# Tokens by phase in each chunk: one layout change across the mixer of a decoder layer

**Trace summary.** One profiled execution on the slowest core, in us unless ns is written; L12 is line 12 of the kernel. 1 busy time (PEld: TensorE's weight loads), 2 busy tenths in 40 slices (PEclk: granted clock), 3 DMA queues, 4 the chain that ended last, 5 costly groups with the idle time before them and its releaser, 6 DMA issues.

```text
span 1500.5 us, 21254 instructions; the slowest of 8 cores (1494.6 to 1500.5 us)
## 1 busy us (share of the span) xinstructions
PE 1273.2 (85%) x7944; PEld 701.7 (47%) x7944; DVE 759.2 (51%) x1150; ACT 430.2 (29%) x714; POOL 123.0 (8%) x112
## 2 busy tenths in 40 slices
PE   1348998999987789989977658899999997999994
PEld 0333333444534455444432234355557883444783
DVE  0472666231299952688479959622223643221234
ACT  1453666102312245336600024011114113111003
POOL 1000000000100000245300000000000000000100
PEclk9967999756999999999998979899999999999997
DMA  8984004620248588211250053535325375562552
GB/s 187 206 153 67 1 0 71 123 44 0 43 118 195 169 198 173 40 29 29 56 85 0 1 99 99 128 47 79 57 29 78 51 141 126 77 92 28 78 78 113
DMA packets 116331, 127.14 MB, mean 85 GB/s; under 512 B 35782, under 2 KB 96838, under 8 KB 116199
## 3 DMA queue, kind: packets, MB, share of 16 engines
q0 software_dynamic: 70640, 67.64, 30.9%
q1 hardware_dynamic: 45591, 58.14, 12.8%
HBM read 171.20 MB, written 23.65 MB: 130 GB/s over the span
## 4 chain that ended last, share of the span: by engine, by line
PE 65%; DVE 14%; issue 10%; DMA 4%; ACT 4%; POOL 1%; DVEq 0%; ACTq 0%; POOLq 0%; SPq 0%
PE ps L339 15%; PE ps L620 11%; PE ps L626 11%; PE ps L642 8%; PE ps L427 4%; PE ps L443 4%; DMA ADA<-w_ada 3%; DVE ps L1029 3%; DVE GP L951 3%; PE ps L467 2%; PE ps L468 2%; PE ps L587 2%; ACT sqj L799 1%; POOL NB L1213 1%; PE ps L389 1%
## 5 line engine op out<-in xcount | busy, mean ns | idle before, releaser
L339 PE MATMUL ps<-hT,WH 128*128 128x512 bf16 (+1 forms) x1280 | 250.1, 353 | 22.3 <-DVE GP L951 22.3
L1091 DVE TENSOR_TENSOR ACTB<-ps,SG 128x512 bf16<-128x512 f32 (+1 forms) x110 | 67.2, 612 | 251.5 <-PE ps L626 247.1
L626 PE MATMUL ps<-h2T,W 128*128 128x512 bf16 (+1 forms) x880 | 181.2, 349 | 4.5 <-DVE X L1104 4.5
L620 PE MATMUL ps<-h2T,W 128*128 128x512 bf16 (+1 forms) x880 | 181.3, 349 | 4.1 <-DVE X L1104 2.4
L339 PEld LDWEIGHTS ps<-hT,WH 128*128 128x128 bf16 x1280 | 114.6, 99 | 147.4 <-issue 39.1
L642 PE MATMUL ps<-W,ACTB 128*128 128x256 bf16 x1496 | 165.3, 273 | 3.5 <-DVE ACTB L1091 1.8
L642 PEld LDWEIGHTS ps<-W,ACTB 128*128 128x128 bf16 x1496 | 146.1, 98 | 21.4 <-issue 4.6
L791 ACT ACTIVATE SG<-ps 128x512 f32<-128x512 f32 (+1 forms) x110 | 58.7, 534 | 254.7 <-PE ps L620 254.7
L620 PEld LDWEIGHTS ps<-h2T,W 128*128 128x128 bf16 x880 | 79.9, 98 | 89.0 <-issue 7.3
L626 PEld LDWEIGHTS ps<-h2T,W 128*128 128x128 bf16 x880 | 79.8, 98 | 89.1 <-issue 7.3
L339 PE MATMUL ps<-CV,WH 128*128 128x512 bf16 x256 | 68.0, 423 | 27.5 <-DVE SA L1032 27.4
(11 more groups left out here) (170 smaller groups left out, 1518.3 us busy)
## 6 DMA issues: line engine op xcount, KB each, us to landing
W<-w_ffn_in POOLq DMA_DIRECT2D x20, 1024.0 KB, 15.2
xin<-xc SPq DMA_DIRECT2D x34, 512.0 KB, 4.9
ADA<-w_ada POOLq DMA_DIRECT2D x6, 2048.0 KB, 29.5
W<-w_ffn_out POOLq DMA_DIRECT2D x8, 1408.0 KB, 12.8
y<-X SPq DMA_DIRECT2D x17, 512.0 KB, 2.9
WH<-w_in POOLq DMA_DIRECT2D x8, 1024.0 KB, 10.4
xd<-GP SPq DMA_DIRECT2D x8, 712.0 KB, 3.9
X<-xd SPq DMA_DIRECT2D x16, 356.0 KB, 5.7
```

Of the source, the lines that this page charges most:

```text
L339: m = pe.matmul(bank(b)[:, 0:w], lhsT=wh[:, k, (j % 4) * 128:(j % 4 + 1) * 128], rhs=src(k, s), start=k == 0, stop=k == KC - 1)
L620: m = pe.matmul(bank(bg)[:, 0:w], lhsT=wv[:, k, jj * 128:(jj + 1) * 128], rhs=h2T[:, k, l0:l0 + w], start=k == 0, stop=k == KC - 1)
L626: m = pe.matmul(bank(bu)[:, 0:w], lhsT=wv[:, k, 512 + jj * 128:512 + (jj + 1) * 128], rhs=h2T[:, k, l0:l0 + w], start=k == 0, stop=k == KC ...
L1091: dve.tensor_tensor(out=ACTB[:, j, l0:l0 + w], in0=bank(bu)[:, 0:w], in1=SG[n % 2][:, 0:w], op=ALU.mult).then_inc(*up("actb", g, j, li))
```

**Starting point.**

| what | value |
|---|---|
| median of 3 runs | 1501.46 us |
| profiled execution, its own time | 1501.55 us |
| span of its slowest core | 1500.5 us |
| TensorE matmul busy | 1273.2 us (85%) |
| VectorE busy | 759.2 us (51%) |
| ScalarE busy | 430.2 us (29%) |
| GpSimd busy | 123.0 us (8%) |
| chain that ended last, TensorE | 65% |
| the same, VectorE | 14% |
| the same, issue | 10% |

**Task.**

```python
h = rmsnorm(x)*(1+scale1) + shift1                  # scales, shifts, gates from c @ w_ada
z, glu_in, gates = split(h @ w_in + b_in)           # 1024 -> 2*1024 | 2*1024 | 2*1024
u, v = split(gelu(z)); v = layernorm(v)
a = (u * (tril(w_s[g]) @ v + b_s[g])) @ w_pa + b_pa # per chunk of 128 positions, 4 groups
ga, gb = split(glu_in); glu = ga * sigmoid(gb)
cv = causal_depthwise_conv(glu, width 31) + conv_b
bb = silu(layernorm(cv)) @ w_pb + b_pb
merged = sigmoid(gA)*a + sigmoid(gB)*bb
x = x + gate1 * (merged @ w_o)
h = rmsnorm(x)*(1+scale2) + shift2
x = x + gate2 * ((silu(gate)*up) @ w_ffn_out)       # gate, up = split(h @ w_ffn_in)
y = rmsnorm(x)                                      # also returned: last GLU rows, last chunk of v
```

**Modification.** The host sorts the prompt's tokens by phase inside each chunk of 128 (xc), and once more by phase over all 2048 (xp); outputs are sorted back on the host. Inside the kernel the right-hand sides hT and U are read in runs of eight tokens, so that a PSUM tile holds 16 phases of 32 tokens. GLU, gA, gB and the merge then write and read runs of 32 or more. SA and SB lie by phase over all 2048 tokens. The tokens of w_s and b_s are sorted likewise; the mask of w_s comes before its transposition, with one permuting copy more. The convolution's BT is built by one multiplication with two broadcast operands instead of eight. The swish of the first 9 layernorm tiles is one Silu on ScalarE, of the other 8 a Sigmoid on ScalarE and a product on VectorE; before, the product of all was on GpSimd; the transposes behind it come one step later. x for the residual is loaded into X1 itself, from the end of gB on, up to four at a time, and not into two buffers. The transposes of gate1 lie inside pb, those of gate2 inside the first FFN.

```diff
+def from_tile(ap2, s):
+    t0, w = ST512[s]
+    if s < 4:
+        return ap2[:, t0:t0 + w].rearrange("p (c s a) -> p s c a", s=16, a=8)
+    return ap2[:, t0:t0 + w]
 def from_h(k, s):
-    return hT[:, k, ST512[s][0]:ST512[s][0] + ST512[s][1]]
+    return from_tile(hT[:, k, :], s)
 def from_u(k, s):
-    return U[:, k, ST512[s][0]:ST512[s][0] + ST512[s][1]]
+    return from_tile(U[:, k, :], s)
-    def phased(ap2, s):
+    def by_phase(ap2, s):
         if s < 4:
-            return ap2[:, 0:2048].rearrange("p (n s) -> p s n", s=16)[:, 4 * s:4 * s + 4, :]
-        return ap2[:, 2048:2176].rearrange("p (q s) -> p s q", s=8)
+            return ap2[:, 0:2048].rearrange("p (s n) -> p s n", n=128)[:, :, 32 * s:32 * s + 32]
+        return ap2[:, 2048:2176]
+    def tile_order(ap2, s):
+        return ap2.rearrange("p (s n) -> p s n", n=32) if s < 4 else ap2
...
 # GLU, VectorE
-                dve.scalar_tensor_tensor(out=GP[:, j, :, a0:a0 + 32].rearrange("p r a -> p a r"),
-                                         in0=pb.rearrange("p (a r) -> p a r", r=16), scalar=bga,
-                                         in1=SGB[:, j, t0:t0 + w].rearrange("p (a r) -> p a r", r=16),
+                dve.scalar_tensor_tensor(out=GP[:, j, :, a0:a0 + 32], in0=tile_order(pb, s), scalar=bga,
+                                         in1=tile_order(SGB[:, j, t0:t0 + w], s),
                                          op0=ALU.add, op1=ALU.mult).then_inc(*up("glu", j, s))
...
 # BT, VectorE
-                for ch in range(8):
-                    o = dve.tensor_scalar(out=BT[i % 3][:, :, ch, :], in0=TW[c % 2][:, q4 * 12:q4 * 12 + 12, :],
-                                          scalar1=mask32[:, ch:ch + 1], scalar2=None, op0=ALU.mult)
-                o.then_inc(*up("bt", i))
+                dve.tensor_tensor(out=BT[i % 3], in0=TW[c % 2][:, q4 * 12:q4 * 12 + 12, :].unsqueeze(2).to_broadcast([128, 12, 8, 16]),
+                                  in1=maskb.unsqueeze(1).to_broadcast([128, 12, 8, 16]),
+                                  op=ALU.mult).then_inc(*up("bt", i))
...
 # pa, VectorE
-                dve.scalar_tensor_tensor(out=SA[:, j, t0:t0 + w], in0=bank(i % 4)[:, 0:w], scalar=vecT[:, j, R_BPA:R_BPA + 1],
-                                         in1=SA[:, j, t0:t0 + w], op0=ALU.add, op1=ALU.mult).then_inc(*up("ma", j, s))
+                sa = by_phase(SA[:, j, :], s)
+                dve.scalar_tensor_tensor(out=sa, in0=tile_order(bank(i % 4)[:, 0:w], s), scalar=vecT[:, j, R_BPA:R_BPA + 1],
+                                         in1=sa, op0=ALU.add, op1=ALU.mult).then_inc(*up("ma", j, s))
...
 # swish, ScalarE (VectorE: NB = NF * SGM for tt >= NSILU; GpSimd: no longer)
+                    if tt < NSILU:
+                        if tt >= 2:
+                            act.wait_ge(*at("ln_tp", tt - 2))
+                        act.activation(out=NB[tt % 2], in_=NF[tt % 3], func=AF.Silu).then_inc(*up("ln_y", tt))
+                    else:
+                        if tt > NSILU:
+                            act.wait_ge(*at("ln_z", tt - 1))
+                        act.activation(out=SGM, in_=NF[tt % 3], func=AF.Sigmoid).then_inc(*up("ln_s", tt))
...
 # merge, VectorE
-            dve.scalar_tensor_tensor(out=pb, in0=pb, scalar=vecT[:, j, R_BPB:R_BPB + 1], in1=phased(SB[:, j, :], s),
+            dve.scalar_tensor_tensor(out=pb, in0=pb, scalar=vecT[:, j, R_BPB:R_BPB + 1], in1=SB[:, j, t0:t0 + w],
                                      op0=ALU.add, op1=ALU.mult).then_inc(*up("pb_g", j, s))
             dve.wait_ge(*at("pb_g", j, s))
-            dve.tensor_tensor(out=phased(SA[:, j, :], s), in0=pb, in1=phased(SA[:, j, :], s), op=ALU.add).then_inc(*up("merged", j, s))
+            dve.tensor_tensor(out=SA[:, j, t0:t0 + w], in0=pb, in1=SA[:, j, t0:t0 + w], op=ALU.add).then_inc(*up("merged", j, s))
...
 # residual, VectorE; x, SyncE
-            dve.tensor_tensor(out=X1[:, tt, :], in0=PS[p], in1=XIN2[tt % 2], op=ALU.add).then_inc(*up("X1", tt))
+            dve.tensor_tensor(out=X1[:, tt, :], in0=PS[p], in1=X1[:, tt, :], op=ALU.add).then_inc(*up("X1", tt))
...
-        sp.wait_ge(*at("ln_n", NTT - 1))
+        sp.wait_ge(*at("gB_mm", KC - 1, NST - 1))
         for tt in range(NTT):
-            if tt >= 2:
-                sp.wait_ge(*at("X1", tt - 2))
-            sp.dma_start(out=XIN2[tt % 2], in_=xc[tt * 128:(tt + 1) * 128, :]).then_inc(*up(f"d_xi{tt % 2}", tt, by=16))
+            if tt == 8:
+                sp.wait_ge(*at("merged", KC - 1, NST - 1))
+            if tt >= 4:
+                sp.wait_ge(*at(f"d_xi{tt % 4}", tt - 4))
+            sp.dma_start(out=X1[:, tt, :], in_=xp[tt * 128:(tt + 1) * 128, :]).then_inc(*up(f"d_xi{tt % 4}", tt, by=16))
...
 # w_s
-        pool.wait_ge(*at("dve_prep", "WTf", 0))
-        pool.affine_select(out=WT, in_=WTf, pattern=[[0, 4], [1, 128]], compare_op=ALU.is_ge, fill=0.0, base=0,
-                           channel_multiplier=-1).then_inc(*up("pool_prep", "WT"))
+        pool.wait_ge(*at("d_ws"))
+        pool.affine_select(out=WTf, in_=WS32, pattern=[[0, 4], [-1, 128]], compare_op=ALU.is_ge, fill=0.0, base=0,
+                           channel_multiplier=1).then_inc(*up("pool_prep", "WSm"))
...
+        dve.wait_ge(*at("pool_prep", "WSm"))
+        dve.tensor_copy(out=WS32.rearrange("p g (s a) -> p g s a", a=8),
+                        in_=WTf.rearrange("p g (a s) -> p g s a", s=16)).then_inc(*up("dve_prep", "WSp"))
         dve.wait_ge(*at("pe_prep", "ws_tp"))
-        dve.tensor_copy(out=WTf, in_=pw).then_inc(*up("dve_prep", "WTf", 0))
+        dve.tensor_copy(out=WT.rearrange("p g (s a) -> p g s a", a=8),
+                        in_=pw.rearrange("p g (a s) -> p g s a", s=16)).then_inc(*up("dve_prep", "WT"))
...
 # gates, TensorE: gate1 inside pb (x is the group), gate2 inside the first FFN
+            if x in (6, 12):
+                gi = x // 6 - 1
+                pe.wait_ge(*at("gx1", gi))
+                claim(4 + 2 * gi, 5 + 2 * gi)
+                for c in range(KC):
+                    m = pe.transpose(chunks(2 + gi)[:, c, :], GXv[:, c, :], ident32)
...
+                if g == 0 and li == 0 and j in (4, 8):
+                    gi = j // 4 - 1
+                    pe.wait_ge(*at("gx2", gi))
+                    claim(4 + 2 * gi, 5 + 2 * gi)
...
```

More of the change, by code:

```diff
@@ L72, in program @@
     xc = din("xc", [T, D])
+    xp = din("xp", [T, D])
     cc = din("cc", [17, D])
@@ L82, in program @@
     w_s = din("w_s", [4, 128, 128])
-    b_s = din("b_s", [1, 512])
+    b_s = din("b_s", [1, 1024])
     w_pa = din("w_pa", [D, D])
@@ L131, in program @@
     mask32 = sb("mask32", [128, 8], F32, o); o += 32
-    maskb = sb("maskb", [128, 8], BF16, o); o += 32
+    maskb = sb("maskb", [128, 8, 16], BF16, o); o += 256
     VEPS = sb("veps", [128, 32], F32, o); o += 128
@@ L201, in program @@
     LCB = sb("LCB", [128, D], F32, OFF_T + 30720)
-    XIN2 = [sb(f"xin2_{i}", [128, D], F32, OFF_S + 8192 + i * 4096) for i in range(2)]
     XNB = [sb(f"xnb{i}", [128, D], F32, OFF_S + i * 4096) for i in range(2)]
@@ L205, in program @@
     GXv = XNB[0].rearrange("p (c t) -> p c t", c=KC)
-    GT1 = sb("GT1", [128, 2, D], F32, OFF_D)
+    GT1 = sb("GT1", [128, 2, D], F32, OFF_T + 24576)
     h2T = sb("h2T", [128, KC, 1152], BF16, OFF_B + 59392)
@@ L275, in program @@
             MID.append(("ncs", 0))
-    LX = [2 + (18 * k) // 5 for k in range(NTT + 2)]
+    LX = [2 + (18 * k) // 5 for k in range(NTT + 3)]
+    NSILU = len([k for k in range(1, NTT + 1) if LX[k] <= 37])
     LATE = []
@@ L281, in program @@
         LATE.append(("grp", x))
-        LATE.extend(("ln", k) for k in range(NTT + 2) if LX[k] == x)
+        LATE.extend(("ln", k) for k in range(NTT + 3) if LX[k] == x)
     CONVQ = []
@@ L395, in tensor_engine @@
         pw = PS[2][:, 0:512].rearrange("p (g t) -> p g t", g=4)
-        pe.wait_ge(*at("d_ws"))
+        pe.wait_ge(*at("dve_prep", "WSp"))
         for g in range(4):
@@ L407, in tensor_engine @@
         pe.wait_ge(*at("dve_prep", "O1"))
-        pe.wait_ge(*at("dve_prep", "WTf", 0))
+        pe.wait_ge(*at("dve_prep", "WT"))
         for g in range(4):
@@ L456, in tensor_engine @@
             Wm = WT if tt < 16 else WTS
-            pe.wait_ge(*(at("pool_prep", "WT") if tt < 16 else at("pool_prep", "WTS")))
+            pe.wait_ge(*(at("dve_prep", "WT") if tt < 16 else at("pool_prep", "WTS")))
             pe.wait_ge(*at("nB", tt))
@@ L532, in tensor_engine @@
             else:
-                tt = i - 2
+                tt = i - 3
                 if 0 <= tt < NTT:
-                    pe.wait_ge(*at("ln_y", tt))
+                    pe.wait_ge(*(at("ln_y", tt) if tt < NSILU else at("ln_z", tt)))
                     claim(6, 7)
@@ L557, in tensor_engine @@
             group("pb_mm", "merged", x, from_cv)
[L560 to L567, removed]
+            if x in (6, 12):
[4 more added lines that the diff above has]
```

(117 more changed lines are left out.)

**Forecast.** The prediction took VectorE, not TensorE, to bound two stages before the FFN. Its terms, 25 + 48 + 10 + 16 + 2 - 7 - 4 = 90 us saved, gave 1411 us, 8 times in 10 between 1388 and 1440.

**Effect.** The edit saved 6.6% of the run time.

The kernel takes 1402.38 us (median of four runs, 1400.71 to 1403.04); the ratio to the kernel before is 0.9344, 95% interval [0.9326, 0.9362], so about 98.5 us of 1501.37 are gone. A few executions of a kernel took longer (1598.7 us was one of four of the kernel before); medians count them, ratios and their intervals do not. The span of the slowest core in the profiled execution is 1401.2 us.

The account below looks back on a forecast made before the run.

Parts of the forecast that it names:

- The GLU stage: Stage before the FFN: gated writes in runs make TensorE the limit, 103 to about 78 us, saving 25.
- The bracket of the forecast: In the GLU stage's term: the convolution's transfers may hold a little; no size given.
- The merge: Stage with w_pb before the FFN: VectorE operations in runs, 110 to about 62 us, saving 48.
- The turned gates: Two stretches of 8 and 17 us go, 16 saved; four groups of transposes return some 7 inside other stages.
- The swish: Between GLU and merge: swish on ScalarE and one more tile of slack close most of TensorE's 13 us idle, 10 saved.
- The longer preparation of w_s: Mask, permutation, then transpose of w_s: estimated to cost 4 us more.
- Early loading of x: Loading of x: it was not waited for much, so 2 us saved.
- The rival: Matmuls reading hT and U in runs of eight double the projection matmuls' 250.1 us; about 1660 us; chance 4%.

**Why the prediction was right.**

The main cause of the measured outcome: VectorE operations with scattered 16-bit operands set the length of two stages. With the merge's two operations in runs, and nothing else changed, the kernel before takes 1449.05 us, about 54 us less; with the GLU's one operation in runs alone it takes 1478.43 us, about 23 us less. Together that is some 76 of the 98.5 us.

The forecast was 1411 us, between 1388 and 1440, by a sum of 90 us; 1402.38 us and 98.5 us were measured. Term by term:

- The GLU stage, forecast to fall from 103 to 78 us and to gain 25. Its mechanism is right: the write fell from 2693 to 754 ns, TensorE's wait from 20.6 to 0.3 us. The stage itself gained more (107.9 to 74.0 us, 33.9), but the stage behind it, gA (the next projection of h, with the convolution among its groups), gave 10.9 back (74.9 to 85.8). The bracket of the forecast, that the convolution's transfers may hold a little, named the right wait in too small a size: in gA TensorE once waited 12.4 us for a PSUM bank that ScalarE had not yet emptied, because ScalarE was waiting for stores of the convolution's result. With seven eighths of that store left out of the changed kernel, this wait was 0.4 us, gA took 77.5 us and the kernel 8 us less. The net, 23, met the forecast's 25 only because two errors, of 9 and 11 us, had opposite signs; that is luck. The convolution's BT, for which the forecast had no term, took VectorE 30.8 us instead of 48.3, but no gain from it is seen: the GLU stage and gA together took 159.8 us in the changed kernel and 158.2 with the GLU's operation in runs alone.
- The merge, forecast to fall from 110 to 62 us and to gain 48. Its mechanism is right too (its sum into SA fell from 2307 to 692 ns, its product with SB from 1208 to 755), but of all terms this one was furthest off in its net. Its stretch was cut at round times, 762 to 872 us, which is neither where the stage began nor where it ended (about 757 and 862). Cut at its first and last matmul it fell from 104.8 to 60.5 us (44.3). The gap behind it, in which TensorE waits for VectorE to finish the last groups, belongs to the merge too: with the merge in runs alone this gap fell from 17.1 to 8.6 us, and the kernel gained 54.
- The turned gates, forecast as 16 saved and 7 returned, so 9. After the merge's share of the gap is taken off, the gap before w_o, where gate1 was turned, fell by 6.1 us (8.6 to 2.5) and the gap before the FFN, where gate2 was, by 6.7 (10.0 to 3.3), 12.8 in all; returned were 1.7 us in the merge's stage (58.8 to 60.5) and 2.1 in the FFN (532.5 to 534.6). The net is 9.0, so the forecast of 9 was met, again with both of its parts too large by about the same. This was read from stages and not tried alone.
- The swish, whose product left GpSimd and whose transposes come one step later, forecast as 10 because TensorE would no longer wait. Changed alone it gave 13.1 us: all of TensorE's 13.3 us of waiting for the product went, not most of it. The forecast named this wait alone. The trace had more: the layernorm's VectorE operation on two SBUF operands took up to 2.85 us where it ran beside that product, and 1.28 us where it did not. How much of the 13.1 us each is worth was not measured.
- The longer preparation of w_s, forecast to cost 4. From the last transposition of the norm to the transposition of w_s the median of the cores grew by 1.8 us (15.3 to 17.1), but the projection gb, some 230 us later, starts at nearly the same time in both kernels (351.1 and 351.4 us, medians of the cores), so almost nothing of it is left there.
- Early loading of x, forecast as 2: the w_o stage went from 78.5 to 78.0 us, so x had hardly been waited for.
- The rival, matmuls slowed by reading hT in runs of eight, did not happen: they took 382 ns after and 386 before. The page "SBUF — State Buffer" of the Trainium skill, in the section on the DMA port swizzle, says that SBUF has lines of 16 bytes, and that consecutive accesses to one line, two or more, run at full bandwidth. Eight bf16 are one such line, and these 382 ns agree.

The sum of the three parts tried alone is 54 + 23 + 13 = 90 us; the 9 us that the stages show for the gates close it to 99.

**What to carry to other kernels.**

When an engine is busy in all of a stage, look first at the mean of one operation against another of the same size whose operands lie in runs; here a factor of 3.6 (2693 against 747 ns) was layout, and the scattering could be moved to a reader that did not mind, TensorE's moving operand in runs of 16 bytes. Cut stages at their first and last instruction, with the gap behind them, not at round times: in the merge's term that was worth 6 us, the largest net error of this sum. And when a stage gets faster, ask which transfers it used to cover; here about a third of the GLU stage's gain (10.9 of 33.9 us) was given back in the stage behind it, and most of that (8.3 us) went to a store that had been hidden.

**What the runs showed of the hardware.**

Scattered writes cost VectorE more than scattered reads. Per operation of 512 elements, reading one bf16 operand at a step of 32 bytes (SB in the merge) took 1208 instead of 755 ns, 0.9 ns more per element; writing bf16 at a step of 356 bytes (GP) took 2693 instead of 754 ns, 3.8 ns more per element. These two steps differ, so the numbers are not like for like; but reading and writing at 32 bytes took 2307 instead of 692 ns, and if the read in it costs what it cost alone, the write at 32 bytes adds some 2.3 ns per element (an estimate from these four times).

Of the VectorE operations that ran beside GpSimd's product, one kind was slowed and others were not. From the kernel before, VectorE and then GpSimd around 688 us (start, length, instruction):

```profile
686.59 0.68 DVE L1016 BATCH_NORM_STATS2 st<-NF 128x6 f32<-128x512 f32 x1
...
687.79 0.35 DVE L993 SCALAR_TENSOR_TENSOR SA<-ps,vecT,SA 128x128 bf16<-128x128 f32 x1
688.06 2.84 DVE L1005 SCALAR_TENSOR_TENSOR NF<-NF,mv,LCG 128x1024 f32<-128x1024 f32 x1
691.41 1.28 DVE L1009 SCALAR_TENSOR_TENSOR NF<-NF,rstd,LCB 128x1024 f32<-128x1024 f32 x1 [0.51 <-POOL rstd L1217]
```

```profile
687.48 2.34 POOL L1213 TENSOR_TENSOR NB<-NF,SGM 128x1024 bf16<-128x1024 f32 x1 [5.13 <-ACT SGM L749]
```

L993, with one operand in PSUM, takes its usual time beside the product of GpSimd; L1005, with two large SBUF operands, ends 1.08 us after the product's end at 689.82, which fits an operation that did almost all its 1.28 us of work only then. Of its 17 operations the seven with over 1.6 us of such overlap took 2.71 to 2.85 us, the nine with none 1.27 to 1.28; with the product off GpSimd all took a mean of 1276 ns. The Trainium skill's page "SBUF — State Buffer", section "Who interferes with whom", says that a VectorE instruction with two SBUF inputs contends with a GpSimd instruction that reads SBUF, and that one with at most one SBUF input, outside the modes that use two ports, does not contend with GpSimd. This trace agrees with both halves: 2.84 against 1.28 us for L1005, and 0.35 us beside the product for L993, whose mean at this shape is 0.344.
